# The doubling inversion of a delta-rule chunk in 32x32 blocks in place of 64x64, with a memory-value product spread over its phases

## The chip, the cores and the metric

One Trainium2 chip, one of its cores. The metric is the device time of one launch in microseconds: the kernel before takes 1409.88 us, the median of three runs (1409.86 to 1410.88).

## What is computed

One inference step of a decoder layer for a prompt of 256 tokens and a sample group of 8 x 4 tokens, all in float32: a combined projection whose columns go to RWKV-7 heads and gated-delta heads, an output projection, cross attention to 256 memory tokens, and a mixture of 32 experts (top 4). The part that changes is the chunked form of the two recurrences. In the reference it reads, for the gated-delta heads,

```
lmat = jnp.where(strict, jnp.einsum('bhnik,bhnjk->bhnij', k_beta, k) * decay, 0.0)
tmat = lax.linalg.triangular_solve(eye + lmat, jnp.broadcast_to(eye, lmat.shape),
                                   left_side=True, lower=True, unit_diagonal=True)
```

and the RWKV-7 recurrence is brought to the same form in the kernel: for each chunk and head the inverse of a unit triangular matrix is needed before the scan over the chunks can run. The memory keys and values (`hm @ wk`, `hm @ wv`, 256 x 1024 each) are computed beside it.

## The kernel before, in words

The program is a sequence of blocks, in each of which every engine runs its own list of instructions in order; semaphores tie them together. `front` (line 285) makes the combined projection, the masks and the decayed keys. `states_and_chunks` (line 1693) does the sample group's step, then the chunk matrices, then the inversion, then the scan over four RWKV chunks and two gated-delta chunks. `read_out` (line 2042) normalises, `attention` and the expert blocks follow.

The inversion (`class Inversion`, line 1091) works on three groups of tiles of 128 partitions x 8 matrices x 64 columns: groups 0 and 1 hold the 16 x 2 RWKV matrices of 64x64 (two heads above each other), group 2 the diagonal 64x64 blocks of the eight 128x128 gated-delta matrices. The inverse is built by doubling: a start for blocks of two (`starts`, line 1137, on VectorE), then five levels 1 to 5. On each level there is for every group an X phase (product of the masked matrix `ct` with the turned inverse `tt`) and a Z phase (product of X with the inverse `tr`), in the order X2 X0 X1 Z2 Z0 Z1. That is 30 phases, each of 8 x 2 = 16 products on 64x64 tiles (`levels`, line 1189; the products are line 1208). Between them ScalarE copies X out of its bank (`copies`, line 1171, the copy is line 1176), VectorE subtracts Z from the inverse (line 1154) and turns the result in 32x32 blocks (`turn`, line 1135), and GpSimd masks the matrix for the next level (`begin_cuts`, line 1131). The off-diagonal block of the gated-delta matrices is joined at the end by three small chains of products (N, P, Q; line 1186).

The order around it is written out by hand. TensorE: the products of `products` (line 1763 to 1776), then the whole value product of memory head 0 (`m.kv.product(pe, "v", 0)`, line 1781: two halves of eight 128x128x256 products each, line 1285), then the levels, then `scan_r(0)`, the joins and the scan (line 1860). VectorE: `mask_products` (line 1785), `starts`, `subtract`. ScalarE: `keep_turns` (line 1804) with the copies of line 1817, the diagonal copies (lines 1168 and 1169), the copy of the value product (line 1310), `copies`. SyncE: state stores (line 1740), then the load of the value weights of head 2 (`m.kv.load(sp, 6)`, line 1914, the transfer is line 1250), which waits until the value product of head 0 is summed, then the stores of the final states. ScalarE waits for the state stores at line 1172, because their source is used as the X buffer.

Of the kernel before, what the change touches and what calls it, by code (L numbers as in the profile page):

```python
# [20 lines left out]
P = 128  # L21
# [172 lines left out]
def mix_heads(nc, a, out, ahead, sb, ps, ident, ones, x, g8, eps, m, st):  # L194
# [90 lines left out]
def front(nc, a, out, sb, ps, ident, ones, x, g8, eps, m):  # L285

    with ExitStack() as st:
# [51 lines left out]
        once = sb(st, "once", [P, NS])  # L339
# [32 lines left out]
        with nc.Block() as block:  # L372
# [487 lines left out]
            def _(dve):  # L860
# [230 lines left out]
class Inversion:  # L1091

    def __init__(self, nc, ps, ident, m, sem, flats, own, mb, gmx, tinv, tinvg):
        NGR, U, LV = 3, 8, 6
        low, high = slice(0, NR), slice(NR, P)
        ct, tt, xt = [flats[4], flats[5], own[0]], own[1:4], flats[0:3]
        ct, tt, xt, (gd, tg) = ([v.rearrange("p (u t) -> p u t", u=U) for v in w] for w in (ct, tt, xt, own[4:6]))
        at = [mb[:, 0:U, 0, :], mb[:, U:2 * U, 0, :], gd]
        tr = [tinv[:, 0:U, :], tinv[:, U:2 * U, :], tg]
        gd_ok, cut, init, c_ok, tg_ok = sem("gd"), sem("cut"), sem("init"), sem("c_ok"), sem("tg_ok")  # L1100
        t_ok = [sem(f"t_ok{g}") for g in range(NGR)]
# [8 lines left out]
        bank = {q: (i + 7) % 8 for i, q in enumerate(order)}  # L1110
        n_bank, p_bank, q_bank = (bank[q] for q in (("X", LV - 1, 2), ("Z", LV - 2, 1), ("Z", LV - 2, 0)))

        def blocks(ap):
            return ap.rearrange("p (u t) -> p u t", u=U)

        def out_of(q):
            return blocks(ps[:, bank[q], :])

        def begin_cuts(pool, mb_ok, rows_done):

            for k, (lv, g) in enumerate(steps):
                if lv > 1:
                    pool.wait_ge(x_done[g], lv - 1)
                elif g == 2:
                    pool.wait_ge(gd_ok, 2)
                else:
                    pool.wait_ge(*mb_ok[g])
                    pool.wait_ge(*rows_done)
                if k:
                    pool.wait_ge(c_ok, k)  # L1130
                nc.gpsimd.tensor_tensor(ct[g], at[g], over(m.lv64[:, lv, :], U), ALU.mult).then_inc(c_ok, 1)

        def turn(g):

            nc.vector.transpose(tt[g], tr[g]).then_inc(t_ok[g], 1)

        def starts(dve):
            for g in range(NGR + 2):
                if g < NGR:
                    if g == 2:  # L1140
                        dve.wait_ge(gd_ok, 2)
                    nc.vector.tensor_tensor(tr[g], at[g], over(m.lv64[:, 0, :], U), ALU.mult).then_inc(cut, 1)
                if 1 <= g <= NGR:
                    dve.wait_ge(cut, g)
                    nc.vector.tensor_tensor(tr[g - 1], over(m.id64[:, :], U), tr[g - 1], ALU.subtract).then_inc(init, 1)
                if g >= 2:
                    dve.wait_ge(init, g - 1)
                    turn(g - 2)
            nc.vector.memset(tinvg[high, :, low], 0.0)

        def subtract(dve):
            for lv, g in steps:
                dve.wait_ge(z_done[g], lv)
                nc.vector.tensor_tensor(tr[g], tr[g], out_of(("Z", lv, g)), ALU.subtract).then_inc(z_ok[g], 1)
                if lv < LV - 1:
                    dve.wait_ge(z_ok[g], lv)
                    turn(g)
            dve.wait_ge(z_ok[2], LV - 1)
            nc.vector.tensor_copy(tinvg[low, :, low], tg[low])
# [2450 lines left out]
```

## Time and profile before

| | us |
|---|---|
| median of three runs (lowest, highest) | 1409.88 (1409.86, 1410.88) |
| the profiled execution | 1409.33 |
| its span, first to last instruction | 1407.6 |
| mean granted TensorE clock of it | 0.994 |
| TensorE, VectorE, ScalarE, GpSimd busy | 1368.5, 518.0, 199.0, 61.7 |

Times in the rows are microseconds from the start of the span. A row of a timeline gives start, length, engine, line, operation, what is written and read, the shape and the count; in brackets the idle time of the engine ahead of it and what ended that. PE is TensorE's products, PEld its weight loads, DVE VectorE, ACT ScalarE, POOL GpSimd, SPq the issues of SyncE. PEclk is the granted clock as a share of the full one. Neighbouring instructions of one kind are merged in a timeline, and ends of products are modelled.

### The profile page before, as it was taken

The numbers are of one execution on the slowest core, as the hardware profiler recorded it, in microseconds if no ns is written. First come the engines' busy times: TensorE is split into PE (matmuls) and PEld (weight loads), VectorE is DVE, ScalarE is ACT, GpSimd is POOL, SyncE is SP. The second block draws the span as 40 slices with busy tenths as digits, with TensorE's granted clock in tenths as the row PEclk, the third lists the DMA queues.
The fourth block names the chain that finished last, engine by engine and source line by source line (L and its number), as shares of the span: only waits on it lengthen the run. The fifth ranks groups of instructions, "written<-read, shape, count | busy, mean of one in ns | idle before, by whom it ended". The sixth has DMA issues, their size and how long they took to land.

```text
span 1407.6 us, 21231 instructions
## 1 busy us (share of the span) xinstructions
PE 1368.5 (97%) x8803; PEld 681.7 (48%) x8803; DVE 518.0 (37%) x1069; ACT 199.0 (14%) x480; POOL 61.7 (4%) x104
## 2 busy tenths in 40 slices
PE   9999999999999999999999999999999999999987
PEld 7777788985774633333333333333333333333322
DVE  3686565564541423222322232222332232223213
ACT  4334222210221200000000000000000000000002
POOL 5010302300000000000000000000000000000000
PEclk9999999999999999999999999999999999999999
DMA  7243635048968699999999999999999999999995
GB/s 236 73 144 108 186 104 130 5 158 235 262 255 361 268 417 420 429 426 431 430 429 430 424 429 431 429 429 429 427 427 429 431 428 429 426 429 426 425 424 217
DMA packets 105696, 472.49 MB, mean 336 GB/s; under 512 B 29060, under 2 KB 79195, under 8 KB 87168
## 3 DMA queue, kind: packets, MB, share of 16 engines
q1 hardware_dynamic: 105312, 470.60, 84.1%
q8 instruction: 70, 1.15, 0.3%
q10 hardware_dynamic: 288, 0.53, 0.1%
q14 instruction: 26, 0.21, 0.0%
HBM read 463.53 MB, written 7.05 MB: 334 GB/s over the span
## 4 chain that ended last, share of the span: by engine, by line
PE 46%; DMA 22%; DVE 0%; ACT 0%; SPq 0%; issue 0%
PE ps L3122 19%; DMA w<-in_w_e_dram 14%; PE ps L3160 13%; PE ps L2711 3%; DMA oT<-in_b_e_dram 3%; DMA wd<-in_w_e_dram 3%; PE ps L3057 3%; DMA wc<-in_w_e_dram 3%; PE ps L2921 2%; PE ps L3087 1%; PE ps L3145 1%; PE ps L2717 1%; PE ps L3051 1%; PE ps L3152 0%; PE ps L2939 0%; PE ps L2971 0%
## 5 line engine op out<-in xcount | busy, mean ns | idle before, releaser
L3381 DVE TENSOR_SCALAR kvb<-ps 128x512 f32<-128x512 f32 x32 | 22.1, 691 | 572.9 <-PE ps L3122 572.9
L3160 PE MATMUL ps<-w,kvb 128*64 128x512 f32 x640 | 143.7, 597 | 10.0 <-DMA w<-in_w_e_dram 9.6
L3122 PE MATMUL ps<-wd,kvb 128*64 128x512 f32 x480 | 108.3, 605 | 1.1 <-DMA wd<-in_w_e_dram 1.1
L3122 PE MATMUL ps<-wa,kvb 128*64 128x512 f32 x480 | 106.4, 595 | 0.8 <-DMA wa<-in_w_e_dram 0.8
L3122 PE MATMUL ps<-wc,kvb 128*64 128x512 f32 x448 | 99.4, 595 | 1.1 <-DMA wc<-in_w_e_dram 1.1
L3122 PE MATMUL ps<-wb,kvb 128*64 128x512 f32 x448 | 98.8, 593 | 1.1 <-DMA wb<-in_w_e_dram 1.1
L3160 PEld LDWEIGHTS ps<-w,kvb 128*64 128x64 f32 x640 | 43.4, 137 | 100.4 <-issue 76.5
L3358 DVE TENSOR_TENSOR x<-x,ps 128x1024 f32<-128x1024 f32 x66 | 79.7, 1212 | 27.3 <-PE ps L3057 27.3
L3297 ACT ACTIVATE kvb<-kvb 128x512 f32<-128x512 f32 x32 | 20.2, 630 | 487.8 <-DVE kvb L3381 487.8
L508 PE MATMUL ps<-yT,wkv 128*128 128x288 f32 x352 | 88.6, 409 | 0.0
L508 PEld LDWEIGHTS ps<-yT,wkv 128*128 128x128 f32 x352 | 66.0, 190 | 20.3 <-issue 2.4
L3122 PEld LDWEIGHTS ps<-wd,kvb 128*64 128x64 f32 x480 | 34.6, 139 | 73.7 <-issue 71.7
L3122 PEld LDWEIGHTS ps<-wa,kvb 128*64 128x64 f32 x480 | 33.3, 137 | 71.9 <-issue 69.6
L3057 PE MATMUL ps<-oT 64*128 64x512 f32 x264 | 65.9, 616 | 0.8 <-ACT oT L3305 0.8
L2711 PE MATMUL ps<-x,yT 128*128 128x256 f32 x256 | 65.0, 396 | 0.0
L3122 PEld LDWEIGHTS ps<-wc,kvb 128*64 128x64 f32 x448 | 30.9, 137 | 68.6 <-issue 64.9
L3122 PEld LDWEIGHTS ps<-wb,kvb 128*64 128x64 f32 x448 | 31.7, 137 | 65.6 <-issue 63.5
L2711 PEld LDWEIGHTS ps<-x,yT 128*128 128x128 f32 x256 | 46.5, 192 | 27.8 <-issue 22.7
L1285 PE MATMUL ps<-wkv,hTm 128*128 128x256 f32 x256 | 57.0, 381 | 1.0 <-PEq L1909 1.0
L3305 ACT ACTIVATE oT<-ps 128x512 f32<-128x512 f32 x32 | 19.1, 597 | 245.3 <-PE ps L3160 245.3
L1285 PEld LDWEIGHTS ps<-wkv,hTm 128*128 128x128 f32 x256 | 48.0, 190 | 8.2 <-issue 1.9
L3057 PEld LDWEIGHTS ps<-oT 64*128 64x128 f32 x264 | 22.6, 186 | 43.1 <-issue 43.1
(649 smaller groups left out, 1624.7 us busy)
## 6 DMA issues: line engine op xcount, KB each, us to landing
w<-in_w_e_dram SPq DMA_DIRECT2D x42, 2048.0 KB, 24.9
wb<-in_w_e_dram SPq DMA_DIRECT2D x12, 4096.0 KB, 29.6
wc<-in_w_e_dram SPq DMA_DIRECT2D x12, 4096.0 KB, 27.2
wd<-in_w_e_dram SPq DMA_DIRECT2D x12, 4096.0 KB, 30.0
wa<-in_w_e_dram SPq DMA_DIRECT2D x12, 4096.0 KB, 26.9
wa<-in_w_e_dram SPq DMA_DIRECT2D x12, 2048.0 KB, 32.8
wb<-in_w_e_dram SPq DMA_DIRECT2D x10, 2048.0 KB, 35.4
wc<-in_w_e_dram SPq DMA_DIRECT2D x10, 2048.0 KB, 31.3
```

The costliest lines, as they stand in the source:

```text
L508: ins = nc.tensor.matmul(ps[:q.n, 6 + t % 2, 0:T], w, hT[:, c, :], start=(c == 0), stop=(c == KC - 1))
L1285: ins = self.nc.tensor.matmul(self.ps[:, self.bank((kind, j)), DX * i:DX * i + DX], self.hTm[:, c, P * i:P * i + P], self.w[:, n % self.NW ...
L2711: nc.tensor.matmul(ps[:, b + h, 0:4 * CAP], h_tm[:, i, P * (HK * h + c):P * (HK * h + c) + P], sel[:, i].rearrange("p e t -> p (e t)"), st ...
L2717: ins = nc.tensor.matmul(ps[m:m + CAP, b + j // 2, 0:4 * CAP], hs[r, c, :], sel[r, 2].rearrange("p e t -> p (e t)"), start=False, stop=Tru ...
L2921: ins = nc.tensor.matmul(ps[:, k, :], oT[:, c, P * i:P * i + P], wo[:, c, 512 * half:512 * half + 512], start=(c == 0), stop=(c == KC - 1))
L3057: ins = nc.tensor.matmul(ps[:, b + half, :], gT[r, i, :], y[r, :], start=True, stop=True)
L3122: ins = nc.tensor.matmul(ps[CAP * half:CAP * half + CAP, b + g, :], xe[:, h, c, :], wu[h][:, c, c0:c0 + 512], start=False, stop=(h == 1 an ...
L3160: ins = nc.tensor.matmul(ps[CAP * half:CAP * half + CAP, b, :], actT[:, c, h, :], wd[:, h, c, 512 * half:512 * half + 512], start=(h == 0 ...
L3297: nc.scalar.activation(th[:, :], hg[:, :], ACT.Tanh, scale=ALPHA / 2).then_inc(th_ok, 1)
L3305: nc.scalar.activation(y[:, :], ps[:, b, :], ACT.Copy, scale=0.5).then_inc(y_ok, 1)
L3358: nc.vector.tensor_tensor(v, v, w, ALU.add).then_inc(add_ok if done is None else done, 1)
L3381: nc.vector.tensor_scalar(hg[:, :], ps[:, b, :], LIMIT, None, ALU.min).then_inc(hg_ok, 1)
```

## The change

The first four (of five) doubling levels run on 32x32 blocks. The masks are cut to 32 columns (`lv32`, `id32`), and the tiles shrink from 128 x 8 x 64 to 128 x 8 x 32 by packing only the diagonal 32x32 blocks. For groups 0 and 1 VectorE packs them with a multiply and a multiply-add by 0/1 columns (`upper`, `lower`), for group 2 ScalarE does it with four copies in place of two. Every phase has 8 x 4 = 32 products on 32x32 tiles, in the four diagonal places of the array. The last level takes the off-diagonal 32x32 blocks straight from the unpacked matrices (`across`), with no mask by GpSimd, and its result is written by VectorE into whole 64x64 inverses; their left halves are written while the last products run. TensorE has seven banks for the phases in place of eight. Of the value product of head 0 only the first half runs ahead of the levels. The eight products of the second half are put one by one ahead of the X and the Z phase of group 2 on levels 1 to 4, the last of them marks it as summed, and ScalarE copies the bank after its last X copy. The load of the value weights of head 2 thus waits for level 4. The wait for the state stores moves from ScalarE to SyncE, ahead of the store of the gated-delta states. The buffers move inside the working area.

```diff
-    m.lv64 = sb(st, "lv64", [P, 6, NR])
+    m.lv32 = sb(st, "lv32", [P, 5, NS])
-    m.id64 = sb(st, "id64", [P, NR])
+    m.id32 = sb(st, "id32", [P, NS])
+    m.half = sb(st, "half", [P, 2])
...
+                d.step(dve, nc.vector.tensor_tensor(m.half[:, 0:1], lvl[:, 5, NS:NS + 1], lvl[:, 5, NR + NS:NR + NS + 1],
+                                                    ALU.add))
+                nc.vector.tensor_scalar(m.half[:, 1:2], m.half[:, 0:1], -1.0, 1.0, ALU.mult, ALU.add)
+                for lv in range(5):
+                    nc.vector.tensor_reduce(m.lv32[:, lv, :], lvl[:, lv, :].rearrange("p (j t) -> p t j", j=4), AXX, ALU.add)
-                    nc.vector.tensor_copy(m.lv64[r, :, :], lvl[r, 0:6, r])
-                    nc.vector.tensor_copy(m.id64[r, :], ident[r, r])
...
-            for k, (lv, g) in enumerate(steps):
+            for k, (lv, g) in enumerate(steps[:-NGR]):
...
-                nc.gpsimd.tensor_tensor(ct[g], at[g], over(m.lv64[:, lv, :], U), ALU.mult).then_inc(c_ok, 1)
+                nc.gpsimd.tensor_tensor(ct[g], at[g], over(m.lv32[:, lv, :], U), ALU.mult).then_inc(c_ok, 1)
...
         def starts(dve):
...
+            for g in range(2):
+                nc.vector.tensor_scalar(at[g], mb[:, U * g:U * g + U, 0, 0:W], upper, None, ALU.mult).then_inc(left_ok, 1)
+            for g in range(2):
+                dve.wait_ge(left_ok, g + 1)
+                nc.vector.scalar_tensor_tensor(at[g], mb[:, U * g:U * g + U, 0, W:2 * W], lower, at[g], ALU.mult,
+                                               ALU.add).then_inc(at_ok, 1)
+            for g in range(NGR):
+                if g < 2:
+                    dve.wait_ge(at_ok, g + 1)
+                else:
+                    dve.wait_ge(gd_ok, 4)
+                nc.vector.tensor_tensor(tr[g], at[g], over(m.lv32[:, 0, :], U), ALU.mult).then_inc(cut, 1)
+            for g in range(NGR):
+                dve.wait_ge(cut, g + 1)
+                nc.vector.tensor_tensor(tr[g], over(m.id32[:, :], U), tr[g], ALU.subtract).then_inc(init, 1)
+            for g in range(NGR):
+                dve.wait_ge(init, g + 1)
+                turn(g)
...
         def diagonal(act):
-            nc.scalar.copy(gd[low], gmx[low, :, 0, low]).then_inc(gd_ok, 1)
-            nc.scalar.copy(gd[high], gmx[high, :, 0, high]).then_inc(gd_ok, 1)
+            for r in quarter:
+                nc.scalar.copy(at[2][r], gmx[r, :, 0, r]).then_inc(gd_ok, 1)
 
         def copies(act):
-            act.wait_ge(m.state_out, 16 * 8 * PAIRS)
             for kind, lv, g in order:
...
+            m.kv.take(act, "v", 0)
             act.wait_ge(n_done, 1)
...
-        def levels(pe, kv_kept):
+        def levels(pe):
             for i, (kind, lv, g) in enumerate(order):
-                if i >= 8:
-                    k8, l8, g8 = order[i - 8]
-                    pe.wait_ge(emptied[k8][g8], l8)
-                elif i == 7:
-                    pe.wait_ge(*kv_kept)
+                if i >= 7:
+                    k7, l7, g7 = order[i - 7]
+                    pe.wait_ge(emptied[k7][g7], l7)
+                if g == 2 and lv < LV - 1:
+                    c = 2 * lv - 2 + (kind == "Z")
+                    ins = m.kv.one(pe, "v", 0, 1, c)
+                    if c == KC - 1:
+                        ins.then_inc(m.kv.summed, 1)
...
                 for u in range(U):
-                    for r in (low, high):
-                        lhs, rhs = {"X": (ct[g][r, u, :], tt[g][r, u, :]), "Z": (xt[g][r, u, :], tr[g][r, u, :])}[kind]
-                        ins = nc.tensor.matmul(dst[r, u, :], lhs, rhs, start=True, stop=True)
+                    for b, r in enumerate(quarter):
+                        to = b if lv < LV - 1 else b ^ 1
+                        if kind == "Z":
+                            lhs, rhs = xt[g][r, u, :], tr[g][r, u, :]
+                        else:
+                            lhs, rhs = ct[g][r, u, :] if lv < LV - 1 else across(g, b, u), tt[g][r, u, :]
+                        ins = nc.tensor.matmul(dst[quarter[to], u, :], lhs, rhs, start=True, stop=True,
+                                               tile_position=(W * b, W * to))
...
-            m.kv.product(pe, "v", 0)
+            m.kv.first_half(pe, "v", 0)
...
-            m.kv.take(act, "v", 0)
...
                 m.kv.load(sp, 6)
+                sp.wait_ge(m.state_out, 16 * 8 * PAIRS)
                 sp.wait_ge(s_ok, 2)
...
-                sp.wait_ge(m.state_out, 16 * 8 * PAIRS)
```

## Rows read from the trace of the kernel before

**Rows 1.** The page: busy time by engine, and the queue that brings code

```profile
PE 1368.5 (97%) x8803; PEld 681.7 (48%) x8803; DVE 518.0 (37%) x1069; ACT 199.0 (14%) x480; POOL 61.7 (4%) x104
...
q8 instruction: 70, 1.15, 0.3%
```

**Rows 2.** Timeline of SyncE's issues, 224 to 430 us

```profile
238.35 0.55 SPq L1250 DMA_DIRECT2D wkv<-in_wv_x_dram  x1
297.97 0.39 SPq L1916 DMA_DIRECT2D out_dram<-rs  x1
...
426.27 0.43 SPq L2596 DMA_DIRECT2D wb<-in_w_e_dram  x1
```

**Rows 3.** Table by stretch: busy us (count) by engine, clock, DMA share, GB/s

```profile
270.00:290.00 20.00, 19.68 (x444) 18.53 (x443) 9.69 (x26) 4.74 (x12) 0.00 (x0) 1.00 0.01 3
```

**Rows 4.** Timeline of all engines, 225 to 300 us

```profile
231.15 7.17 PE L1285 MATMUL ps<-wkv,hTm 128*128 128x256 f32 x32
...
231.74 0.62 ACT L1168 COPY area<-area 64x512 f32<-64x512 f32 x1
...
238.58 1.15 PE L1208 MATMUL ps<-area 64*64 64x64 f32 x32 [0.26 <-DVE area L1135]
...
242.28 1.13 PEld L1208 LDWEIGHTS ps<-sst,stage_c 64*64 64x64 f32 x34
...
244.94 0.95 PEld L1208 LDWEIGHTS ps<-sst,stage_c 64*64 64x64 f32 x29 [1.54 <-issue]
...
256.00 2.06 PE L1208 MATMUL ps<-sst,stage_c 64*64 64x64 f32 x64
...
271.48 0.22 PE L1860 MATMUL ps<-v_c,yT 64*64 64x64 f32 x1
```

**Rows 5.** Timeline of VectorE, in the front and in the inversion

```profile
111.44 0.68 DVE L880 TENSOR_SCALAR kvb<-pg,cwh 128x312 f32<-128x312 f32 x2 [5.42 <-ACT lastc L724]
...
233.03 0.69 DVE L1142 TENSOR_TENSOR area<-area,lv 128x512 f32<-128x512 f32 x1 [2.81 <-ACT area L1169]
...
256.24 0.69 DVE L1154 TENSOR_TENSOR area<-area,ps 128x512 f32<-128x512 f32 x1 [2.22 <-PE ps L1208]
...
259.60 0.71 DVE L1135 STREAM_TRANSPOSE area<-sst 128x512 f32<-128x512 f32 x1
```

**Rows 6.** DMA view of 242.53-242.55, 246.35-246.37, 250.33-250.35, 253.8-253.9: packets started, MB, share

```profile
q8 instruction: 1, 0.02, 317.5%
...
q8 instruction: 1, 0.02, 330.9%
...
q8 instruction: 1, 0.02, 273.8%
...
q8 instruction: 1, 0.02, 54.8%
```

**Rows 7.** Table by stretch for line 1208 alone: TensorE products, weight loads

```profile
244.93:248.74 3.81, 3.80 (x126) 3.80 (x126) 1.00 0.02 6
248.74:252.69 3.95, 3.95 (x130) 3.81 (x128) 1.00 0.01 4
...
252.55:252.69 0.14, 0.14 (x4) 0.00 (x1) 1.00 0.00 0
```

**Rows 8.** Line 2953: durations ns, first and last start, form

```profile
L2953 PE MATMUL ps<-ident,kvb x8: 191/202/212, 459.6 to 459.7; 32*32 32x32 f32 x8
```

**Rows 9.** Groups by form: operations of 256 columns on VectorE and ScalarE

```profile
L1896 DVE TENSOR_SCALAR be<-ps 128x256 f32<-128x256 f32 x4 | 1.7, 425 | 5.7 <-PE ps L1860 5.7
...
L1907 ACT COPY be<-ps 128x256 f32<-128x256 f32 x4 | 1.5, 372 | 3.8 <-PE ps L1860 3.8
```

**Rows 10.** DMA issues, 230 to 270 us: count, KB, us to landing

```profile
wkv<-in_wv_x_dram SPq DMA_DIRECT2D x1, 1024.0 KB, 7.4
```

**Rows 11.** Line 936: durations ns, start, form

```profile
L936 DVE TENSOR_REDUCE once<-ident x1: 370/370/370, 16.3 to 16.3; 128x32 f32<-128x128 f32 x1
```

**Rows 12.** Table by stretch, clock behind small products

```profile
470.40:473.80 3.40, 3.40 (x14) 2.94 (x13) 1.85 (x9) 2.06 (x3) 0.00 (x0) 0.50 0.99 424
```

More of the change, by code:

```diff
@@ L1091, with __init__ @@
 class Inversion:
-    def __init__(self, nc, ps, ident, m, sem, flats, own, mb, gmx, tinv, tinvg):
-        NGR, U, LV = 3, 8, 6
+    def __init__(self, nc, ps, ident, m, sem, room, gone, mb, gmx, tinv, tinvg):
+        NGR, U, LV, W = 3, 8, 6, 32
         low, high = slice(0, NR), slice(NR, P)
[L1096 to L1099, printed above, removed]
+        quarter = [slice(W * i, W * i + W) for i in range(4)]
+        at, tt, tr, ct = ([room.take(U, W) for _ in range(NGR)] for _ in range(4))
+        xt = [gone.take(U, W) for _ in range(NGR)]
+        joined = Room(room.ap[:, room.at - 2 * U * W:room.at]).take(U, NR)
+        upper, lower = m.half[:, 0:1], m.half[:, 1:2]
         gd_ok, cut, init, c_ok, tg_ok = sem("gd"), sem("cut"), sem("init"), sem("c_ok"), sem("tg_ok")
+        left_ok, at_ok = sem("left"), sem("at_ok")
         t_ok = [sem(f"t_ok{g}") for g in range(NGR)]
@@ L1133, in turn @@
         def turn(g):
-            nc.vector.transpose(tt[g], tr[g]).then_inc(t_ok[g], 1)
+            nc.vector.transpose(tt[g].rearrange("p u t -> p (u t)"), tr[g].rearrange("p u t -> p (u t)")).then_inc(t_ok[g], 1)
         def starts(dve):
[L1138 to L1148, printed above, removed]
+            for g in range(2):
+                nc.vector.tensor_scalar(at[g], mb[:, U * g:U * g + U, 0, 0:W], upper, None, ALU.mult).then_inc(left_ok, 1)
@@ L1149, in starts, with whole @@
+            for g in range(NGR):
[4 more added lines that the diff above has]
+                turn(g)
             nc.vector.memset(tinvg[high, :, low], 0.0)
+        def whole(g):
+            if g < 2:
+                return [(slice(0, P), tinv[:, U * g:U * g + U, :])]
+            return [(r, tinvg[r, :, r]) for r in (low, high)]
@@ L1159, in subtract @@
-            nc.vector.tensor_copy(tinvg[low, :, low], tg[low])
-            nc.vector.tensor_copy(tinvg[high, :, high], tg[high])
+            for g in row:
+                for r, dst in whole(g):
+                    nc.vector.tensor_scalar(dst[:, :, 0:W], tr[g][r], upper[r], None, ALU.mult)
+            for g in row:
+                dve.wait_ge(z_done[g], LV - 1)
+                for r, dst in whole(g):
+                    ins = nc.vector.scalar_tensor_tensor(dst[:, :, W:2 * W], tr[g][r], lower[r], out_of(("Z", LV - 1, g))[r],
+                                                         ALU.mult, ALU.subtract)
+                ins.then_inc(z_ok[g], 1)
@@ L1281, in part, with one @@
     def part(self, pe, kind, j, i):
+        for c in range(KC):
+            ins = self.one(pe, kind, j, i, c)
+        return ins
+    def one(self, pe, kind, j, i, c):
         n = j + HX * (kind == "v")
-        for c in range(KC):
-            ins = self.nc.tensor.matmul(self.ps[:, self.bank((kind, j)), DX * i:DX * i + DX],
-                                        self.hTm[:, c, P * i:P * i + P], self.w[:, n % self.NW, c, :],
-                                        start=(c == 0), stop=(c == KC - 1))
-        return ins
+        return self.nc.tensor.matmul(self.ps[:, self.bank((kind, j)), DX * i:DX * i + DX],
+                                     self.hTm[:, c, P * i:P * i + P], self.w[:, n % self.NW, c, :],
+                                     start=(c == 0), stop=(c == KC - 1))
     def turn(self, pe, j):
@@ L1826, in keep_turns @@
             inv.diagonal(act)
-            m.kv.take(act, "v", 0)
-        flats = ([stage_flat[:, 512 * j:512 * j + 512] for j in range(4)]
-                 + [m.rs[:, 512 * j:512 * j + 512] for j in range(2)])
-        inv = Inversion(nc, ps, ident, m, sem, flats, [work[:, 512 * j:512 * j + 512] for j in range(6)], mb, gmx, tinv,
+        inv = Inversion(nc, ps, ident, m, sem, Room(area[:, 4352:4352 + 12 * 256]), Room(m.rs[:, :]), mb, gmx, tinv,
                         tinvg)
@@ L1924, in _ @@
                 rows.spread(pool)
-                inv.begin_cuts(pool, [(v_done, 1 + by_dve.index(("mb", 2 * g + 1))) for g in range(2)],
-                               (rows.row_done, 2))
+                inv.begin_cuts(pool)
             @block.tensor
@@ L1931, in _ @@
                 products(pe)
[L1932 removed]
+                inv.levels(pe)
                 scan_r(0)
```

48 lines of the change are left out of this document (25 added, 23 removed).

## Prediction

> **What bounds the kernel now.** I read the page first. TensorE is busy for 97% of the span, but that is a union over pipelined records and says little about one stage. What I took from the page is the code: TensorE's 8803 products and as many weight loads came in through queue q8 as 70 packets, so one packet of code holds 17,606 / 70 = 251.5 TensorE records [rows 1].
>
> Then the issues of SyncE, to see whether time won or lost in the inversion reaches the end. Between the value-weight load at 238.35 and the state store at 297.97 SyncE issues nothing; the first expert weights follow at 426.27 [rows 2]. From 270 to 290 us the DMA engines move 3 GB/s [rows 3]. No long transfer runs beside the inversion, and each later one is released by work behind it. I let a shift of the inversion's end reach the end of the kernel one for one.
>
> Then the timeline of the stage. The value product runs from 231.15 for 7.17 us, the first doubling product starts at 238.58, the first product of the scan at 271.48 [rows 4]. The 30 phases (X and Z, five levels, three groups) take 32.9 us, 6.6 a level, and where they follow each other 0.93 us each (64 records in 2.06 us less the 0.2 of the last one's end). A phase has 16 products in the code and shows 32 MATMUL records and as many weight loads, 64 records. VectorE does subtract and transpose for three groups from 256.24 to 260.31, 4.07 us of a level, with two of the six phases behind them [rows 5]. That is the chain which the change shortens.
>
> The timeline has a second thing. In the middle of a phase, after 34 weight loads, TensorE stops and goes on at 244.94, 1.5 us later, with no semaphore to wait for [rows 4]. A packet of code had begun 2.4 us earlier, at 242.54. The next begin at 246.36, 250.34 and 253.86 [rows 6]. From 244.93 to 248.74 TensorE runs 126 products and 126 loads, 252 records, and as many again to 252.69; just ahead of that, from 252.55, once more no load is busy, and it ends 2.35 us behind the start of a packet [rows 6, 7]. I read this as code that is asked for one packet ahead, when TensorE enters the packet before: 1.2 to 1.6 us until it starts (244.94 to 246.36, 248.74 to 250.34, 252.69 to 253.86), 2.35 to 2.40 from there until its first instruction runs. The turn is 3.88 us by the two pauses (7.75 / 2) and 3.75 by the packets' starts (7.50 / 2). The stage already runs at about the rate at which its code arrives.
>
> **The change, part by part.**
>
> *Products.* A phase gets 8 x 4 = 32 products in place of 16, 128 records in place of 64. Thirty phases are 3840, the eight spread value products 32, the join at the end 32: 3904 records. They are smaller: eight MATMUL records on 32x32 tiles, four products in four column groups, start within 0.1 us [rows 8], so the array itself would pass a phase in at most 0.8 us. But 3904 records are 15.5 packets of code. I place the next border some 100 records in (252 records ahead of the one at the pause, and TensorE stands 32 records earlier in its code because half the value product has moved); the packet behind that border is there too, and entering it starts the first turn. The 3800 records from there need 15 turns. I take 3.8 us, between the two measured values, since the DMA engines will be as idle: 0.4 + 15 x 3.8 = 57.4 us. At 3.55 us (shortest start and 2.35) it would be 53.6, at 4.0 (longest start and 2.40) 60.4. Against 32.9 the stage is **24.5 us longer**, bounds 20.7 and 27.5.
>
> The Trainium skill (Advanced Engine Details and Errata, section ISA Cache) gives TensorE 128 KB of code cache in lines of 16 KB, 256 instructions, and adds that there are only two lines. By two lines the forecast stands; by eight, which 128 KB would make, code would be fetched well ahead and the first rival below would come true. The pauses behind a packet's start agree with two.
>
> *Halved work elsewhere.* Tiles of 128x512 become 128x256. VectorE's operation goes from 0.69 to about 0.43 us, ScalarE's copy to 0.37 [rows 5, 9]. Per level that is some 1.6 us off the VectorE chain, and less on GpSimd. I cost all of it at nothing: two phases per 3.8 us of code leave each step more time than it needs. If code were not the limit this is the gain (first rival).
>
> *Start.* The first half of the value product ends at 231.15 + 3.6 = 234.7, but the doublings start only when VectorE has turned all groups. The diagonal copies begin at 231.74 [rows 4]; four of 0.37 in place of two of 0.62 end at 233.2. Six VectorE operations filled 233.03 [rows 5] to the first X at 238.58; seven of half the width behind the last diagonal copy take 7/6 x 5.5 / 2 = 3.2 us, the masks of the other two groups are done by then. With 0.6 for the signals the first X comes at about 237.0, **1.6 us earlier** (bounds 0.5 and 3).
>
> *Value product and its weight load.* The eight spread products (0.45 us each by rows 4) and the copy of the bank, now behind the last X copy, lie in time in which TensorE waits for code: nothing; without that cover 3.6 and 0.6 us. SyncE's load of the next value weights, 1 MB and 7.4 us to land [rows 10], waits for the eighth product and so moves from the first level to the fourth, still ahead of the scan behind which it is used. The wait for the state stores moves from ScalarE to SyncE; behind it only the state store is queued, and the stores were issued ahead of the load. But the load crosses packets of code. Before, a packet was due 252 records ahead of the pause, at about 239.7, and started only at 242.54 with that load in flight, 1.3 to 1.6 us later than the others; the pause came from it and is inside the 32.9. Now the stage can't absorb any of this: **1.7 us** on top (0 to 3.5, one packet or two).
>
> *Tail.* The last subtraction on the way to the scan is half as wide: **0.3 us** less (0 to 1).
>
> *Masks ahead.* In the front VectorE loses four small copies and gets five reductions of 0.37 us [rows 11] and two tiny steps, about +1.3 us net at 82 us. It idles 5.42 us for ScalarE before 111.44 [rows 5]: nothing, or 1.3 if that is no slack for the chain between.
>
> *Clock.* Stretches at half clock exist, 470.4 to 473.8 at 0.50 behind small products [rows 12]. TensorE will work perhaps 1.5 us in each 3.8. In the stage a half clock changes nothing; one such stretch left over into the scan costs up to 1.7. I take **0.5** (0 to 3).
>
> Sum against the profiled execution (1409.33 us, span 1407.6, 0.55 below the median of the runs): 24.5 - 1.6 + 1.7 - 0.3 + 0.5 = +24.8, **1434 us**.
>
> **The rivals.**
>
> *Code keeps up* (faster). If the next packet can be asked for earlier than I read, array and VectorE set the pace. A level is then 6 x 0.43 = 2.6 us of VectorE, one X phase, a spread product and one Z phase with their ends, about 1.9: 4.5 in place of 6.6, five levels -10.5, start -1.6, tail -0.3: 1397 us. For it: no row shows more code asked for per microsecond than now, so the limit is seen only at its edge. Against it: pauses without a semaphore, whole packets apart, each 2.4 us behind a packet's start. A level has some 780 records, 3.1 packets; it comes true in full when a turn takes 1.4 us.
>
> *Products queue at the bank or the issue* (slower, another mechanism). If records pass no faster than now, 32 products' records in 0.93 us or 29 ns each, a phase is 1.86 us, thirty 55.7, with the spread products 59.3: 26.4 us more than before, less 1.6 at the start, 1434 us. Against it: eight starts within 0.1 us in rows 8, though these share one row group. The Trainium skill (TensorEngine Tiling (Array Packing), section Restrictions and Gotchas) says that row tiles cannot use one PSUM bank at the same time, which would make this true; the phases of now, two row tiles writing one bank, show no such queue that I could see.
>
> *Nothing to measure.* Gain and code stall cancel: 0.4 + 15 turns of 2.1 us would end where the stage ends now, start and load counted. No row shows a turn under 3.5.
>
> **How the numbers follow.** Forecast 0.70, bank or issue 0.10, code keeps up 0.17, cancelling 0.03. The forecast's own range is 1427 to 1440 (turns 20.7 to 27.5, load and clock 0 to 6.5 in place of 2.2, not all at one end). The range from 1420 to 1442 takes in the second rival and turns down to 2.9 us; it leaves out the faster cases and the ends, 2 in 10. A measurement of this kernel tells 0.2%, 2.8 us, from no change. Slower by more than that: forecast, bank and a little of the rest, 0.81; faster 0.17; within it 0.02.
>
> **What the profile afterwards would show.** Right: q8 carries 1920 / 251.5 = 7 to 8 packets more, some 78, with starts 3.6 to 4 us apart through the stage; TensorE's records in it come in bursts of about 250 and then pause without a semaphore, each pause ending 2.4 us behind a packet's start; the first X product stands near 237, the scan near 294; GpSimd, ScalarE and VectorE idle more; all later rows are shifted by one amount. Wrong: phases of 0.5 to 0.8 us with VectorE's transpose as what they wait for (code keeps up), records 25 to 30 ns apart without pauses (bank or issue), or packets of code in the stage under 3 us apart. A later row that keeps its old time would show the shift absorbed, and the step that passes it on one for one would be wrong.

## The result, and the profile after

The changed kernel takes 1436.88 us, the median of four runs (1435.78 to 1438.31), against 1410.13 us for the kernel before, measured beside it (1409.86 to 1410.88). The ratio is 1.0189, 95% interval 1.0172 to 1.0207: slower by 27 us, where 24.8 was forecast. The profiled execution took 1438.31 us, its span 1436.6. In one run below (code twice) two of five executions took some 44 us longer at a lower granted clock (0.96 in place of 0.99); its median and its ratio leave them out.

The page: busy time by engine, and the queue that brings code. These lines answer to [rows 1].

```profile
PE 1375.8 (96%) x9763; PEld 683.3 (48%) x9763; DVE 512.8 (36%) x1079; ACT 196.1 (14%) x482; POOL 49.7 (3%) x101
...
q8 instruction: 77, 1.26, 0.4%
```

TensorE has 960 products and 960 loads more and hardly more busy time (7 us). VectorE, ScalarE and GpSimd have less to do than before. Seven packets of code more came in. Nothing here looks like 27 us; it has to be looked for in the stage.

The timeline of SyncE's issues, 224 to 460 us, answers to [rows 2].

```profile
277.74 0.55 SPq L1290 DMA_DIRECT2D wkv<-in_wv_x_dram  x1
326.71 0.39 SPq L1957 DMA_DIRECT2D out_dram<-rs  x1
...
454.95 0.66 SPq L2635 DMA_DIRECT2D wb<-in_w_e_dram  x1
```

The state store comes 28.74 us later than before (326.71 against 297.97), the first expert weight 28.68 later, the end of the span 29.0. So the loss lies ahead of the state store, and everything behind it is shifted by one amount.

The timeline of the start of the inversion, all engines, answers to the first lines of [rows 4] and to [rows 5].

```profile
232.08 4.15 PE L1330 MATMUL ps<-wkv,hTm 128*128 128x256 f32 x18
232.68 1.68 ACT L1200 COPY area<-area 32x256 f32<-32x256 f32 x4
...
234.44 2.70 POOL L1144 TENSOR_TENSOR area<-area,lv 128x256 f32<-128x256 f32 x3 [56.80 <-ACT area L1200]
234.73 2.69 DVE L1165 TENSOR_TENSOR area<-id,area 128x256 f32<-128x256 f32 x3
237.34 1.08 DVE L1148 STREAM_TRANSPOSE area<-area 128x256 f32<-128x256 f32 x3
...
238.48 1.89 PE L1247 MATMUL ps<-area 32*32 32x32 f32 x176 [2.24 <-DVE area L1148]
```

The first X product stands at 238.47 by its weight load, as before (238.58). But this execution is 0.95 us late since 14 us: TensorE's product of line 529 in the front (line 530 here) stands at 15.11 instead of 14.16, behind a SyncE issue of 1.40 us that took 0.29 before. The kernel before with the spread alone (below) shows the same late issue (1.35 us) without any of the change's masks, and two other runs of the changed kernel don't show it; it belongs to the execution. Without it the start is 1.06 us earlier. VectorE's three subtractions take 2.69 us together; they lie beside GpSimd's three masks of 2.70. The kernel before has the same beside its own masks: one subtraction takes 0.68 us while GpSimd is idle and 1.76 beside a mask.

```profile
229.54 0.68 DVE L1145 TENSOR_TENSOR sst<-id,sst 128x512 f32<-128x512 f32 x1
...
233.08 1.77 POOL L1131 TENSOR_TENSOR area<-area,lv 128x512 f32<-128x512 f32 x1 [56.38 <-ACT area L1169]
...
233.64 1.76 DVE L1145 TENSOR_TENSOR sst<-id,sst 128x512 f32<-128x512 f32 x1
```

The timeline of TensorE's products in the levels: those rows that stand behind a wait for which the profile shows no semaphore (`issue`), and the first product of the scan.

```profile
242.08 0.44 PE L1247 MATMUL ps<-area 32*32 32x32 f32 x16 [1.71 <-issue]
...
249.12 1.36 PE L1247 MATMUL ps<-area 32*32 32x32 f32 x127 [0.93 <-issue]
252.50 0.38 PE L1247 MATMUL ps<-area 32*32 32x32 f32 x22 [2.02 <-issue]
...
264.26 0.64 PE L1247 MATMUL ps<-area 32*32 32x32 f32 x28 [2.27 <-issue]
...
275.81 0.74 PE L1247 MATMUL ps<-area 32*32 32x32 f32 x35 [2.06 <-issue]
...
284.95 0.70 PE L1247 MATMUL ps<-area 32*32 32x32 f32 x35 [3.08 <-issue]
...
293.27 0.76 PE L1247 MATMUL ps<-area,rs 32*32 32x32 f32 x40 [2.24 <-issue]
...
296.86 0.80 PE L1900 MATMUL ps<-v_c,yT 64*64 64x64 f32 x10
```

There are 14 such rows from 242.08 to 293.27, one every 254 to 256 records (products and loads): 13 turns in 51.19 us, 3.94 each. Before, the stage had one longer than 0.2 us [rows 4]. In the same stretch the queue of code, in the DMA view of 239 to 295 us, has

```profile
q8 instruction: 15, 0.25, 1.9%
```

15 packets, 3.4 to 5.0 us apart; each of the 14 rows starts 2.2 to 2.8 us behind the start of one. From first X to scan the stage takes 58.39 us in place of 32.90.

The table by stretch: after its length the busy us (count) of TensorE's products and loads, VectorE, ScalarE, GpSimd, then the granted clock, DMA share and GB/s.

```profile
238.47:296.86 58.39, 37.66 (x1950) 31.30 (x1951) 13.33 (x32) 6.65 (x17) 6.52 (x9) 0.57 0.08 23
296.86:326.71 29.85, 29.35 (x599) 27.59 (x592) 11.32 (x32) 5.42 (x15) 0.00 (x0) 0.86 0.01 3
...
270.00:290.00 20.00, 11.30 (x608) 9.26 (x611) 4.30 (x12) 1.94 (x6) 0.00 (x0) 0.50 0.18 56
290.00:305.21 15.21, 12.80 (x328) 12.11 (x317) 3.88 (x8) 2.47 (x6) 0.00 (x0) 0.50 0.02 4
305.21:320.00 14.79, 14.65 (x316) 13.71 (x318) 6.49 (x19) 3.16 (x10) 0.00 (x0) 1.00 0.01 2
```

TensorE works in bursts and falls to 0.50 of its clock (1.2 GHz); it is back at 2.4 GHz from 305.21, some 8 us into the scan. The scan with the state's read-off, from its first product to the state store, takes 29.85 us against 26.49 before. The whole difference of the two profiled executions is then 0.95 (front) - 1.06 (start) + 25.49 (levels) + 3.36 (scan) + 0.24 (all behind) = 28.98 us, which is 1438.31 - 1409.33.

### The profile page after: what moved, and what is told of

The parts are those of the page before. It is cut to its first block, busy times and chain, and to the rows that moved or that the text cites. A ratio compares the mean times of both kernels' runs of the same rounds, so it can differ in the third digit from the quotient of the medians.

```text
span 1436.6 us, 23156 instructions
## 1 busy us (share of the span) xinstructions
PE 1375.8 (96%) x9763; PEld 683.3 (48%) x9763; DVE 512.8 (36%) x1079; ACT 196.1 (14%) x482; POOL 49.7 (3%) x101
## 4 chain that ended last, share of the span: by engine, by line
PE 47%; DMA 20%; DVE 1%; SPq 0%; issue 0%; ACT 0%; DVEq 0%
PE ps L3161 20%; PE ps L3199 13%; DMA w<-in_w_e_dram 12%; PE ps L2750 3%; PE ps L3096 3%; DMA oT<-in_b_e_dram 3%; DMA wd<-in_w_e_dram 3%; DMA wc<-in_w_e_dram 3%; PE ps L2960 2%; PE ps L3126 1%; PE ps L3184 1%; PE ps L2756 1%; PE ps L3090 1%; PE ps L3191 0%; PE ps L2978 0%; PE ps L3010 0%
## 5 line engine op out<-in xcount | busy, mean ns | idle before, releaser
L1330 PE MATMUL ps<-wkv,hTm 128*128 128x256 f32 x256 | 61.6, 395 | 1.0 <-PEq L1949 1.0
```

What stands on the lines that cost most here:

```text
L1330: return self.nc.tensor.matmul(self.ps[:, self.bank((kind, j)), DX * i:DX * i + DX], self.hTm[:, c, P * i:P * i + P], self.w[:, n % self.N ...
```

## The experiments

Times are medians, with the lowest and highest run, and ratios (95% intervals) stand against the kernel before in the same series (1409.88, 1409.60 and 1408.81 us). "Levels" is first X to first product of the scan, "scan" from there to the state store, both from the profiled execution.

| kernel | us | ratio, 95% | levels | scan |
|---|---|---|---|---|
| before | 1410.13 | | 32.90 | 26.49 |
| changed | 1436.88 | 1.0172 to 1.0207 | 58.39 | 29.85 |
| before, code twice (three of five) | 1434.69 (1432.90 to 1436.03) | 1.0134 to 1.0209 | | |
| before, code half more | 1420.45 (1419.46 to 1421.25) | 1.0044 to 1.0099 | 44.41 | 26.47 |
| changed, wide products | 1433.29 (1431.90 to 1437.14) | 1.0141 to 1.0204 | 56.88 | 27.31 |
| changed, value ahead | 1437.38 (1434.86 to 1439.29) | 1.0158 to 1.0220 | 57.89 | 29.36 |
| before, load late | 1408.82 (1407.53 to 1410.15) | 0.9985 to 1.0002 | 31.82 | 26.49 |
| before, value spread | 1412.44 (1411.81 to 1416.88) | 1.0009 to 1.0029 | 35.16 | 26.49 |
| before, masks | 1408.69 (1407.82 to 1411.52) | 0.9986 to 1.0003 | 34.96 | 26.49 |
| changed, a quarter of the products | 1406.72 (one run) | | 28.61 | 29.14 |
| before, other order | 1408.70 (1405.41 to 1413.47) | 0.9987 to 1.0009 | 31.15 | 26.49 |
| before, other order, load late | 1405.33 (1404.78 to 1406.73) | 0.9964 to 0.9985 | 29.26 | 26.48 |

**More code on the kernel before.** Two runs, ahead of every product of the levels, or of every second:

```diff
                         lhs, rhs = {"X": (ct[g][r, u, :], tt[g][r, u, :]), "Z": (xt[g][r, u, :], tr[g][r, u, :])}[kind]
+                        nc.tensor.matmul(dst[r, u, 0:1], lhs, rhs[:, 0:1], start=True, stop=True)
                         ins = nc.tensor.matmul(dst[r, u, :], lhs, rhs, start=True, stop=True)
```

> The kernel before, in which each of the 64x64 products of the levels is preceded by a copy of itself that streams one column only into the same place (the result is the same): 3840 records in place of 1920, with next to no work for the array. Theory (code arrives one packet per turn of 3.8 to 3.9 us): the levels take 15.2 turns, 57 to 61 us in place of 32.9, with pauses of over 1 us that have no semaphore, some 252 records apart, each ending 2.2 to 2.5 us behind the start of a packet; the kernel is 25 to 31 us slower, the upper end if the scan begins at half clock. Rival one (the array's columns, or the bank they are written to, set the time): 0 to 3 us slower. Rival two (every record costs some 29 ns at the issue): also about 28 us slower, but with records evenly 29 ns apart and no pauses.

> The same with a copy ahead of every second product only: 2880 records. Theory: 11.4 turns, the levels take 43 to 47 us, the kernel is 11 to 15 us slower, up to 18 if the scan begins at half clock; the time goes with the number of records, not with the number of columns. Columns or bank: 0 to 2 us slower. A record's own price at the issue: 14 us slower without pauses.

Measured: 24.8 us and 10.6 us slower (1434.69 and 1420.45 against 1409.88), each just under the theory's range (25 to 31, 11 to 15). The time goes with the number of records, not of columns: the first rival of each is out. But the pauses that the theory foresaw did not come: each trace has one wait without a semaphore, of 0.7 to 0.8 us near 244, and behind it none over 0.4 us. That is the sign of the last rival, so these two runs don't show that the code sets the pace. The timeline of TensorE in the first of them, at the start of the levels:

```profile
238.48 0.29 PE L1208 MATMUL ps<-area 64*64 64x1 f32 x4 [0.25 <-DVE area L1135]
238.59 0.35 PE L1209 MATMUL ps<-area 64*64 64x64 f32 x4
238.73 0.28 PE L1208 MATMUL ps<-area 64*64 64x1 f32 x4
...
241.53 0.28 PE L1208 MATMUL ps<-area,rs 64*64 64x1 f32 x4
```

Four products of one column and four of 64 follow each other 13 times from 238.48 to 241.53: 0.235 us for eight, 29.3 ns a pair of load and product. From the first of a four of one column to the first of a four of 64 it is 0.08 to 0.11 us, back again 0.14 to 0.15: a pair with one column takes more than half as long as one with 64. At the mean price the 960 added pairs are 28 us without any wait for code. On 64x64 tiles the price of a pair and the arrival of code (3.87 us for 126 pairs is 30.7 ns) are too close to be told apart so. From 244.9 us on the profiled execution of the first run has its levels at half clock, so it gives no levels to compare:

```profile
250.00:330.00 80.00, 80.00 (x1506) 80.00 (x1504) 15.61 (x23) 7.03 (x12) 11.48 (x9) 0.50 0.01 3
```

**Twice the columns with the same code** on the changed kernel tells them apart, since its pairs are much cheaper:

```diff
+                    us = slice(u, u + 2) if u < U - 1 else slice(u, u + 1)
+                    n = W * (us.stop - u)
...
-                        ins = nc.tensor.matmul(dst[quarter[to], u, :], lhs, rhs, start=True, stop=True,
+                        ins = nc.tensor.matmul(dst[quarter[to], u, 0:n], lhs, rhs, start=True, stop=True,
```

> The changed kernel, in which each 32x32 product streams 64 columns (its own 32 and 32 of the neighbouring matrix, which land in a place that the next product overwrites or nobody reads): the same records, twice the columns, the same result. Theory: packets of code still start 3.6 to 4.1 us apart and the levels stay at 57 to 60 us; the pauses shrink because the products fill them. If the busier array keeps the clock up, the scan is up to 3.4 us shorter than in the changed kernel: 1432 to 1438 us. Rival (bank or columns set the time of the changed kernel's phases): the levels grow by 15 us or more, 1450 us and up.

Measured: 1433.29 us, levels 56.88. TensorE's products behind an `issue` wait (line 1250 is the product of the levels, line 1903 one of the scan), and the table of the two stretches:

```profile
241.14 0.38 PE L1250 MATMUL ps<-area 32*32 32x64 f32 x16 [1.18 <-issue]
244.87 1.31 PE L1250 MATMUL ps<-area,rs 32*32 32x64 f32 x82 [1.08 <-issue]
...
295.29 0.28 PE L1903 MATMUL ps<-v_c,yT 64*64 64x64 f32 x3 [0.57 <-issue]
```

```profile
237.39:294.27 56.88, 40.56 (x1950) 35.13 (x1950) 13.32 (x32) 6.65 (x17) 6.51 (x9) 0.88 0.08 24
294.27:321.58 27.31, 26.24 (x602) 24.44 (x592) 11.32 (x32) 5.42 (x15) 0.00 (x0) 1.00 0.01 3
```

From 241.14 to 295.29 are the records of 14 packets, 3.87 us each, against 3.94 with half the columns. The array's work doubled and the stage did not grow: columns and banks do not set its time, the code does. The clock was 0.88 in the levels and 1.00 in the scan, and the scan is 2.54 us shorter than in the changed kernel (27.31 against 29.85). It is still 0.82 longer than before; the last wait for code, the row at 295.29, now falls into the scan, whose first product stands at 294.27.

**The spread undone** on the changed kernel, and **the spread alone** on the kernel before:

```diff
-                if g == 2 and lv < LV - 1:
-                    c = 2 * lv - 2 + (kind == "Z")
-                    ins = m.kv.one(pe, "v", 0, 1, c)
...
-            m.kv.first_half(pe, "v", 0)
+            m.kv.product(pe, "v", 0)
```

> The changed kernel with the spread undone: the whole value product runs ahead of the levels again, and the load of the value weights of head 2 goes out at its old place. Theory: the eight products lie in time in which TensorE waits for code or for VectorE, so the levels and the total stay within 1.5 us of the changed kernel (first X between 238.5 and 239.0; the transfer again lies beside the first packets of code and makes one of the first pauses 1 to 1.7 us longer, in place of one at 278). Rival (the spread products cost their own time): 3 to 4 us faster than the changed kernel if that time was on the path in the levels and is hidden ahead of them. Rival (the spread is what wins time): 2 us or more slower than the changed kernel.

> The kernel before with the spread alone: the second half of the value product goes one product ahead of each phase of group 2, seven banks in place of eight, the copy of the value product behind the X copies, the load of the value weights at level 4; the levels stay on 64x64. Theory: 32 records less ahead of the first X and 32 more in the levels, and the transfer leaves the first packets for a later one; eight products of 0.45 us now lie in levels that are close to both limits (code and VectorE). From 1.6 us faster (all of them under VectorE's chain) to 2 us slower (all of them on TensorE's path); I take 0 to 1 us slower. If the whole loss of the change came from the spread it would be 25 us slower, which I exclude.

On the changed kernel nothing moves: 1437.38 us, and levels and start together are 0.2 us longer (levels 57.89 in place of 58.39; first X at 238.38, 0.7 later when both are counted from the front's product at 14 to 15 us: it waits for the end of the value product). Its turns, by the first and last of 14 rows, are (292.64 - 242.28) / 13 = 3.87 us:

```profile
242.28 0.59 PE L1242 MATMUL ps<-area 32*32 32x32 f32 x27 [2.16 <-issue]
246.02 1.45 PE L1242 MATMUL ps<-area,rs 32*32 32x32 f32 x91 [1.81 <-issue]
...
292.64 0.80 PE L1242 MATMUL ps<-area,rs 32*32 32x32 f32 x42 [1.64 <-issue]
```

The transfer of the value weights, issued at 238.49 in this run, makes none of the pauses longer; the theory had one longer by 1 to 1.7 us. In the changed kernel, issued at 277.74, it lies ahead of the longest one, 3.08 us at 284.95 where all others are 0.2 to 2.3, and in the run with wide products, issued at 276.55, again ahead of the longest, 3.10 at 283.77.

On the kernel before the same eight products cost 2.8 us (1412.44 against 1409.60), above the expected range that ended at 2. VectorE's wait for the Z phase of group 2 and TensorE's spread products (two records each):

```profile
258.62 0.69 DVE L1154 TENSOR_TENSOR area<-area,ps 128x512 f32<-128x512 f32 x1 [3.08 <-PE ps L1212]
265.77 0.69 DVE L1154 TENSOR_TENSOR area<-area,ps 128x512 f32<-128x512 f32 x1 [3.08 <-PE ps L1212]
```

```profile
256.80 0.70 PE L1294 MATMUL ps<-wkv,hTm 128*128 128x256 f32 x2
...
260.38 0.70 PE L1294 MATMUL ps<-wkv,hTm 128*128 128x256 f32 x2
```

A level is 7.15 us long in place of 6.29, VectorE waits 3.08 in place of 2.22 [rows 5]: 0.86 us a level, the two products in it. The levels grew by only 2.26 us, since the first pause is gone here too. There the products have no cover; in the changed kernel the wait for code covers them.

**The load alone** on the kernel before:

```diff
+                sp.wait_ge(*inv.ready[0])
                 m.kv.load(sp, 6)
```

> The kernel before with one edit: SyncE's load of the value weights of head 2 (1 MB) waits until the last group of the inversion is ready, in place of the sum of the value product. Theory (that transfer holds up a packet of code, which is inside the 32.9 us of the levels): the pause of 1.5 us at 243 us shrinks to 0.3 us or vanishes, the packet ahead of it starts at about 241, and the kernel is 1 to 1.7 us faster, unless the weights now come late for the scan's products. Rival (the pause is the ordinary turn of the code and has nothing to do with the transfer): no change, within 0.3 us.

The pause at 243 us is gone: the weight loads of the phases run on through it,

```profile
242.82 1.98 PEld L1208 LDWEIGHTS ps<-sst,stage_c 64*64 64x64 f32 x64
```

and the levels take 31.82 us, 1.08 less. The kernel is 0.8 us faster (1408.82 against 1409.60), with an interval that still holds no change. The packet that started at 242.54, 4.0 us behind the first X, starts here at 240.64, 1.5 us behind it. So the transfer did hold up the packet, as [rows 6] were read, and that cost the levels about 1 us and not 1.7.

**The masks alone** on the kernel before: three reductions and a step more in the front.

```diff
+                for lv in range(3):
+                    ins = nc.vector.tensor_reduce(m.lv64[:, lv, 0:NS], lvl[:, lv, :].rearrange("p (j t) -> p t j", j=4), AXX, ALU.add)
+                d.step(dve, ins)
```

> The kernel before with three reductions of 0.37 us and one more step on VectorE where the changed kernel makes its masks (their results are not used otherwise: they are written ahead of the masks that overwrite them): about 1.3 us more work of VectorE at 82 us. Theory (VectorE idles 5.42 us for ScalarE before 111.44): no change, within 0.3 us. Rival (VectorE's front is on the path): 1.3 us slower, and every row from there on later by it.

No change: 1408.69 against 1409.60, and the first X stands at 239.15, 0.57 later than before, of which 0.56 are there at 14 us already. The levels of its profiled execution took 34.96 us though nothing in them was edited. The wait behind the packet that meets the transfer was 0.6 us longer, and behind it the clock fell: 29 products take 1.73 us where they took 1.08 before,

```profile
246.12 1.73 PE L1211 MATMUL ps<-sst,stage_c 64*64 64x64 f32 x29 [2.00 <-issue]
```

and from 246 to 250 us the mean granted clock is 0.57 in place of 1.00. From this row to VectorE's next subtraction for group 2 it is 6.46 us in place of 5.00. One execution can thus differ from another by 2 us in the levels: 0.6 through this one packet and 1.5 through a stretch at half clock behind it. On 64x64 tiles, where the products fill the stage, half clock is not free.

**A quarter of the products** in levels 2 to 5 of the changed kernel:

```diff
-                    for b, r in enumerate(quarter):
+                    for b, r in list(enumerate(quarter))[slice(u % 4, u % 4 + 1) if lv > 1 else slice(4)]:
```

> The changed kernel, in which levels 2 to 5 issue only one of the four 32x32 products of each matrix (the other three are left out, so the inverse is not the reference's); level 1 is whole. Everything else, the operations of VectorE, ScalarE and GpSimd with their sizes and waits among it, stays. It shows what the packing would have been worth if its code had cost nothing. Theory: levels 2 to 5 have 768 records (3 turns, 11.6 us), less than the engines behind them need, so the code no longer sets the pace: a level takes 4 to 5 us (4.5 by the prediction's first rival, against 11.6 in the changed kernel and 6.3 to 6.6 before), TensorE's waits in them have the transpose of VectorE or the copy of ScalarE as releaser, and the levels together take 28 to 33 us in place of 58. Rival (the chain of VectorE, ScalarE and signals is hardly shorter than before): a level of 6 us or more, and the packing would be worth nothing even without the code.

VectorE's first subtraction of levels 1, 2 and 3:

```profile
250.34 0.42 DVE L1181 TENSOR_TENSOR area<-area,ps 128x256 f32<-128x256 f32 x1 [3.16 <-PE ps L1247]
...
254.94 0.42 DVE L1181 TENSOR_TENSOR area<-area,ps 128x256 f32<-128x256 f32 x1 [2.13 <-PE ps L1247]
...
259.54 0.42 DVE L1181 TENSOR_TENSOR area<-area,ps 128x256 f32<-128x256 f32 x1 [2.13 <-PE ps L1247]
```

A level is 4.60 us, with the clock at 0.50, and the levels together are 28.61 us although the first of them is whole. That is 1.7 us less than the 6.29 of before. But these 1.7 us are not the halved work of the other engines alone. The run leaves out three quarters of the array's work together with its code, which shortens a level; half clock and the two value products in it lengthen it. A burst of whole phases in the changed kernel at half clock takes 15 ns a pair:

```profile
271.83 1.92 PE L1247 MATMUL ps<-area 32*32 32x32 f32 x127 [0.48 <-issue]
```

At that price the 48 pairs left out of each of the two phases that a level waits for (X of group 1, Z of group 2) would take back 1.4 us, by an estimate from this row. The kernel as a whole took 1406.72 us, only 2.1 less than before: its scan is 2.65 us longer, its first 6.7 us at half clock. So how much the packing would be worth without its code is not shown.

**Another order on the kernel before.** Since VectorE waits 2.22 us on each level for a Z phase that stands behind the last X phase, the phases can be exchanged without one instruction more:

```diff
-        order = [(kind, lv, g) for lv in range(1, LV) for kind in "XZ" for g in row]
+        order = [(q[0], lv, int(q[1])) for lv in range(1, LV) for q in ("X2", "X0", "Z2", "X1", "Z0", "Z1")]
```

> The kernel before with another order of its phases on each level: X2 X0 Z2 X1 Z0 Z1 in place of X2 X0 X1 Z2 Z0 Z1. VectorE waits 2.22 us on each level for the Z phase of group 2, which stands behind the X phase of group 1, and that one waits for VectorE's last transpose; the new order takes this loop apart without one instruction more or less. If VectorE's chain alone held the levels, a level would fall from 6.3 to about 5 us. Theory (code arrives at one packet of some 252 records per 3.87 us): a level has 384 records and can't go under 5.9 us, so the levels are 1.5 to 2.5 us shorter and the kernel 1407 to 1408.5 us. Rival (a pair of records costs 29 ns and the code is no limit at all in this kernel): 5.6 us a level, 3 to 4 us faster. Rival (neither: the stage is held by something else): no change.

> The same order, and the load of the value weights of head 2 behind the inversion (as in the run that moved this load alone, which was 0.8 us faster with an interval that held no change). Theory: where the code is the limit the packet held up by the transfer counts in full, so this run is 1 to 1.7 us faster than the one with the order alone, 1405.5 to 1407.5 us. Rival (the transfer holds up nothing): within 0.5 us of the order alone.

The order alone gives no change that can be told: 1408.70 us, with runs from 1405.41 to 1413.47. In its profiled execution the levels are 1.75 us shorter, as the theory had it, and the first expert weight is issued 2.19 earlier (424.08 against 426.27 in [rows 2]), yet it ends 2.0 us later. The granted clock of 460 to 490 us is 0.83 in it,

```profile
460.00:490.00 30.00, 29.18 (x158) 17.90 (x158) 12.43 (x48) 7.49 (x14) 0.88 (x2) 0.83 0.52 218
```

and 0.94 in the kernel before: 10.2 us at half clock in place of 3.4. That is where most of its 4 us went: the same operations come 2.19 us earlier than before at 465 us (an issue of SyncE, 462.69 against 464.88) and 1.47 later at 501 (ScalarE). Why the clock fell there, and whether that is why the runs scatter, stays open.

With the load moved behind the inversion as well the kernel takes 1405.33 us, 3.5 us less than before, ratio 0.9974 (0.9964 to 0.9985): faster than both kernels. It is 3.4 us faster than the order alone, where 1 to 1.7 was expected, and just under its expected range (1405.5 to 1407.5). Of the 5.1 us between the profiled executions' spans (1402.5 against 1407.6) 3.3 are there at the state store (294.67 against 297.97). The rest comes behind it, 0.6 of it by 479 us, past a stretch that the kernel before ran at half clock [rows 12] and this execution did not. VectorE's waits for the Z phase of group 2:

```profile
253.35 0.69 DVE L1154 TENSOR_TENSOR area<-area,ps 128x512 f32<-128x512 f32 x1 [1.08 <-PE ps L1208]
...
259.05 0.69 DVE L1154 TENSOR_TENSOR area<-area,ps 128x512 f32<-128x512 f32 x1 [1.08 <-PE ps L1208]
...
264.75 0.69 DVE L1154 TENSOR_TENSOR area<-area,ps 128x512 f32<-128x512 f32 x1 [1.08 <-PE ps L1208]
```

A level takes 5.70 us, the wait is 1.08. The theory's floor of 5.9 us a level did not hold: 5.70 us for 192 pairs are 29.7 ns a pair, the rival's price. In that kernel TensorE has no pause left, and what holds a level is its own 384 records, with the code just in time (in 239 to 268.2 us eight packets).

## Why the prediction was right

The result lies 2.9 us above the forecast and inside its own range. By its steps:

- **Products.** Right, and the mechanism too: 77 packets where 78 were expected, bursts and pauses without a semaphore, each of the 14 rows 2.2 to 2.8 us behind the start of a packet. The turn was 3.87 us in two runs (wide products, value ahead) and 3.94 in the changed kernel; 3.8 was taken. One turn of 5.0 us in the changed kernel and in the wide run lies beside the transfer; without it the others are 3.85 and 3.78. Levels and load together were 24.5 + 1.7 - 0.3 = 25.9 us more, measured 25.49. The Trainium skill (Advanced Engine Details and Errata, section ISA Cache) was read as two lines of 256 instructions, and the trace agrees with that reading: fourteen waits, one in each 254 to 256 records.
- **Halved work.** Right at nothing, because TensorE waits for code. What it would be worth without the code is not shown: a level of the run with a quarter of the products is 1.7 us shorter than before, but with less work for the array too. The rival "code keeps up" failed in its condition. That its level of 4.5 us is near the 4.60 of that run is luck: its sum has whole phases, the run a quarter of the products, at half clock.
- **Start.** The sign and the bounds were right (1.06 us earlier, taken 1.6). The sum of VectorE's seven operations had no room for what the timeline shows: three subtractions of 2.69 us beside GpSimd's masks, where operations of that width took 0.42 and 0.38 us elsewhere. That GpSimd's work stretches them is read from the rows of both kernels (0.68 against 1.76 us before) and was not tested by a run of its own.
- **Value product.** Right at nothing under the wait for code (value ahead: 1437.38 against 1436.88), and the price without that cover was given: 3.6 us for eight products, measured 0.86 a level on the kernel before, 3.4 in four.
- **Weight load.** Right in kind, too large: beside it two packets stand 5.0 us apart in the changed kernel and 5.1 in the wide run, all others 3.4 to 4.3, so it cost some 1.1 us and not 1.7. In one run (value ahead, issued at 238.49) it cost nothing. Why it did cost on the kernel before, issued at 238.35, was not settled.
- **Masks.** Right: nothing.
- **Clock.** The one term outside its bounds. The prediction held half clock to be free in the stage and took 0.5 us (0 to 3) for what is left over into the scan. The scan became 3.36 us longer: 2.54 of it went away in the run with wide products, whose scan ran at 2.4 GHz, and 0.82 is left there, where the last wait for code falls into the scan. The step that failed is "one such stretch left over": it was no short stretch as in [rows 12] but 51 us at half clock, 254.01 to 305.21, and it ended only some 8 us into the scan. Three kernels agree on its price: 6.7, 7.2 and 8.4 us of the scan at half clock (quarter of the products, value ahead, changed) go with a scan 2.65, 2.87 and 3.36 us longer, 0.4 us for each. By that estimate all of the 3.36 is the clock, and the 0.82 belong to the wide run alone.
- **Pass-through.** Right: 28.74, 28.68 and 29.0 us at the store, the expert weights and the end.
- **Rivals.** "Products queue at the bank or the issue" gave the same 1434 us, and fell: 127 products, each with its load, pass in 1.36 us at full clock (the row at 249.12), under 11 ns a pair where it needed 29, and twice the columns cost no time. The Trainium skill (TensorEngine Tiling (Array Packing), section Restrictions and Gotchas) speaks against row tiles that share a PSUM bank; no queue of that kind shows in these bursts.

## What to carry to other kernels

Before a product is cut into smaller tiles, count the instructions and not only the columns: divide TensorE's records of the stage by the records in a packet of code, multiply by the turn that the trace shows (here 252 records and 3.87 us), and compare with the stage's time. Then look for the pauses: in the two runs with more code on 64x64 tiles the count came near the time although hardly a pause was there, because a pair's own price was about the same. A stage with many small products can be bound by its code while every engine has idle time, and work that is hidden there costs its full price in a kernel without the wait. Look at the order of phases first: exchanging two of them and moving one transfer away from the packets of code gave 3.5 us with no product added.

## What was not expected of the hardware

A pair of weight load and product on 64x64 tiles takes 29 to 30 ns at full clock even where half of the products stream one column instead of 64, while 32x32 tiles pass in under 11 ns a pair, in a burst. The turn of the code hardly depends on TensorE's clock: without the turn beside the transfer it is 3.87 us with the levels mostly at half clock (value ahead), 3.85 at a mean of 0.57 (changed) and 3.78 at 0.88 (wide products). And TensorE can be at half clock with its records back to back: in the profiled execution of the run with twice the code it stayed at 0.50 from 250 to 330 us, in which products and loads were busy throughout; why is open.
